# Small loads in SyncE's queue, and gate and up of four gated feed-forward stages made by columns

### What does this kernel compute?

```python
def _swiglu(x, wg, wu, wd):
    return (jax.nn.silu(x @ wg) * (x @ wu)) @ wd
# relu stage: f = square(relu(h @ w_ff1)) @ w_ff2
# first mixer, in part:
def spatial_gating(z, ln_g, ln_b, w_s, b_s):
    u, v = jnp.split(z, 2, axis=-1)
    v = layer_norm(v, ln_g, ln_b)
    ...
    mixed = jnp.einsum('hts,bcshd->bcthd', w, v) + b_s.T...
    return u * mixed.reshape(Bn, S, A_WIDTH)
```

### What does the change do?

1. The 14 small loads and a table, 1.28 MB on GpSimd's queue before, are issued by SyncE after the memory tokens and chunk 3, ahead of chunk 4; the gating unit's mixing comes one step later in the plan.
2. In the four gated stages, gate and up of blocks 1 to 4 (of 0 to 5) are made in column form. The transposes of these blocks are left out. Gate and up use the same four PSUM banks in turn.
3. Because silu needs the scaled gate, the tokens' scales are spread once per stage over a tile by a new word `R`: VectorE spreads them over columns, TensorE transposes two tiles, ScalarE copies them out. The scale of up is applied after the down product.

```diff
-BLOCK_GLU = ("ga{b} s T{a} gb{b} G{b}.0 G{b}.1 s ua{b} s ub{b} H{b}.0 H{b}.1 s da{a} s db{a} s ")
-LAST_GLU = ("ma5.0 T4 ma5.1 s mb5.0 G5.0 H5.0 mb5.1 G5.1 H5.1 s da4.0 T5 db4.0 d5.0 ")
+FIRST_GLU = "ga1.0 R T0 gb1.0 Y1.0 ga1.1 s gb1.1 Y1.1 s ua1 s ub1 Z1.0 Z1.1 s da0 s db0 s "
+BLOCK_GLU = "ga{b} s gb{b} Y{b}.0 Y{b}.1 s ua{b} s ub{b} Z{b}.0 Z{b}.1 s da{a} s db{a} s "
+LAST_GLU = ("ma5.0 ma5.1 s mb5.0 G5.0 H5.0 mb5.1 G5.1 H5.1 s da4.0 T5 db4.0 d5.0 ")
...
-             "taps4 K3 s mix taps5 Va0 s mix_raw taps6 Vb0 s taps7 Va1 s Vb1 s mix_out q0 conv_mean s conv_sq "
+             "taps4 K3 s taps5 Va0 mix s mix_raw taps6 Vb0 s taps7 Va1 s Vb1 s mix_out q0 conv_mean s conv_sq "
...
-ROW_BLOCKS = {"relu": 0, "glu0": 6, "glu1": 6, "glu2": 6, "glu3": 6}
+ROW_BLOCKS = {kind: (0, 1) if kind == "relu" else (0, 5) for kind in FFN}
...
                 if c == 3:
                     load_mem()
-                    sp.dma_start(tab[:, P:TABLE_COLS], table[:, P:TABLE_COLS]).then_inc(tab_in, 16)
+                if c == 4:
+                    load_small()
...
-                    pool.dma_start(dst, src).then_inc(small_in, 16)
+                    sp.dma_start(dst, src).then_inc(small_in, 16)
...
+                elif word.name == "Y":
+                    act.wait_ge((half_used, used)[t], AT_CHUNK[kind, "gb", b] + 1)
+                    act.wait_ge(hraw_done, TT * (beta - 1) + t + 1)
+                    act.copy(gate[:, t, :].rearrange("p (a s) -> p a s", a=2), ps[:, pair, 256:512]).then_inc(low_out, 1)
+                    act.wait_ge(gate_scaled, 8 * (FFN.index(kind) - 1) + 2 * (b - 1) + t + 1)
+                    act.activation(gate[:, t, :], gate[:, t, :], ACT.Silu).then_inc(gate_done, 1)
...
+                if word.name in "YZ":
+                    to = (gate if word.name == "Y" else hraw)[:, t, :]
+                    total, first = to.rearrange("p (a s) -> p a s", a=2), ps[:, 4 + 2 * t:6 + 2 * t, 0:256]
+                    ...
+                    dve.tensor_tensor(total, first, total, ALU.add).then_inc(sum_done, 1)
+                    dve.wait_ge(sum_done, count)
+                if word.name == "R":
+                    for i in range(TT):
+                        dve.wait_ge(r_pre, TT * (word.at + 1) + i + 1)
+                        dve.tensor_scalar(scale_in[:, i * P:i * P + P], ident, 0.0, rstd[:, k + i:k + i + 1],
+                                          ALU.mult, ALU.add).then_inc(scale_spread, 1)
...
+                elif word.name == "Y":
+                    dve.wait_ge(scale_out, FFN.index(kind))
+                    dve.tensor_tensor(total, total, scale_row.rearrange("p (a s) -> p a s", a=1).broadcast_to([P, 2, S]),
+                                      ALU.mult).then_inc(gate_scaled, 1)
...
+                        dve.tensor_tensor(to, to, gate[:, t, :], ALU.mult).then_inc(hraw_done, 1)
...
+                for pair in halves_of(word):
+                    if first and is_up:
+                        pe.wait_ge(sum_done, sums_count(kind, b, 0, pair))
+                    elif first and b - 1 not in ROW_BLOCKS[kind]:
+                        pe.wait_ge(sum_done, sums_count(kind, b - 1, 1, pair))
...
+                    for j in (2 * pair, 2 * pair + 1):
+                        o, cols = ps[:, 4 + j, :], slice(j * P, j * P + P)
+                        for i in range(4):
+                            k = 4 * last + i
+                            pe.matmul(o, wh[:, i, cols], h_both[:, :, k, :], start=first and i == 0, stop=False)
+                            ins = pe.matmul(o[:, 0:256], wl[:, i, cols], hT[0][:, k, :], start=False, stop=last and i == 3)
+                    finish(ins, word, pair)
...
+            def spread_scales(kind):
+                for t in range(TT):
+                    pe.wait_ge(scale_spread, TT * (FFN.index(kind) - 1) + t + 1)
+                    ins = pe.transpose(ps[:, 0, t * P:t * P + P], scale_in[:, t * P:t * P + P], ident)
+                ins.then_inc(scale_turned, 1)
```

More of the change, by code:

```diff
@@ L72 @@
             "ub0.1 H0.1 s ")
-BLOCK_GLU = ("ga{b} s T{a} gb{b} G{b}.0 G{b}.1 s ua{b} s ub{b} H{b}.0 H{b}.1 s da{a} s db{a} s ")
-LAST_GLU = ("ma5.0 T4 ma5.1 s mb5.0 G5.0 H5.0 mb5.1 G5.1 H5.1 s da4.0 T5 db4.0 d5.0 ")
-GLU = HEAD_GLU + "".join(BLOCK_GLU.format(a=b - 1, b=b) for b in range(1, 5)) + LAST_GLU
+FIRST_GLU = "ga1.0 R T0 gb1.0 Y1.0 ga1.1 s gb1.1 Y1.1 s ua1 s ub1 Z1.0 Z1.1 s da0 s db0 s "
+BLOCK_GLU = "ga{b} s gb{b} Y{b}.0 Y{b}.1 s ua{b} s ub{b} Z{b}.0 Z{b}.1 s da{a} s db{a} s "
+LAST_GLU = ("ma5.0 ma5.1 s mb5.0 G5.0 H5.0 mb5.1 G5.1 H5.1 s da4.0 T5 db4.0 d5.0 ")
+GLU = HEAD_GLU + FIRST_GLU + "".join(BLOCK_GLU.format(a=b - 1, b=b) for b in range(2, 5)) + LAST_GLU
 HEAD_RELU = ("ua0.0 add1 s ub0.0 gain1 s ua1.0 turn1 sq1 ub1.0 G0.0 H0.0 ua0.1 s ub0.1 G0.1 H0.1 s ua1.1 T0 s "
              "ub1.1 G1.0 H1.0 G1.1 H1.1 s da0 s db0 T1 s ")
-BLOCK_RELU = "ua{b} s ub{b} C{b}.0 C{b}.1 s da{a} s db{a} s "
+BLOCK_RELU = "ua{b} s ub{b} Z{b}.0 Z{b}.1 s da{a} s db{a} s "
 RELU = (HEAD_RELU + "".join(BLOCK_RELU.format(a=b - 1, b=b) for b in range(2, 7)) +
-        "ua7 s ub7 C7.0 C7.1 s da6.0 db6.0 da7.0 db7.0 ")
+        "ua7 s ub7 Z7.0 Z7.1 s da6.0 db6.0 da7.0 db7.0 ")
 HEAD_QK = ("qa0.0 add1 s qb0.0 gain1 s sq1 rq0.0 ka0.0 turn1 kb0.0 tq0.0 rk0.0 qa0.1 s qb0.1 tk0.0 rq0.1 s ka0.1 "
@@ L118 @@
 N_NORMS = len(STAGES)
-BY_COLUMNS = 2
-ROW_BLOCKS = {"relu": 0, "glu0": 6, "glu1": 6, "glu2": 6, "glu3": 6}
+ROW_BLOCKS = {kind: (0, 1) if kind == "relu" else (0, 5) for kind in FFN}
 TURN_HALVES = {"turn": (0, 1), "turna": (0,), "turnb": (1,)}
@@ L178, with turns_before, gates_before, sums_count @@
           for kind in ("cross", "diff", "near")}
+def turns_before(kind, b):
+    return 2 * FFN.index(kind) + ROW_BLOCKS[kind].index(b)
+def gates_before(kind, b):
+    return b if kind == "relu" else 2 + 6 * (FFN.index(kind) - 1) + b
+def sums_count(kind, b, up, t):
+    if kind == "relu":
+        return 2 * (b - 2) + t + 1
+    return 12 + 16 * (FFN.index(kind) - 1) + 4 * (b - 1) + 2 * up + t + 1
 QK0 = {"cross": 0, "diff": 2, "near": 6}
@@ L302, in build @@
         eps_col = sb("eps_col", [P, 1])
-        row_sq = sb("row_sq", [P, TT, 2])
+        late = sb("late_scale", [P, TT, 2])
+        scale_row, scale_in = qT[:, 0, :], qT[:, 1, :]
         first_gain, ones = t1[0:1, 0, :], vv[0:1, 0, 0:P]
@@ L329, in build @@
             sem(n) for n in ("gate_done", "hraw_done", "hid_turned", "hid_hi_done", "hid_lo_done"))
-        low_out, sum_done, row_sq_set = sem("column_low_sums_out"), sem("column_sums_done"), sem("row_squares_set")
+        low_out, sum_done, gate_scaled, late_set = (
+            sem(n) for n in ("column_low_sums_out", "column_sums_done", "column_gates_scaled", "late_scale_set"))
+        scale_spread, scale_turned, scale_out = (sem(n) for n in ("scale_spread", "scale_turned", "scale_row_out"))
         s_ready, m_ready, e_ready, p_ready, t_ready, pt_ready, o_ready, o_hi, o_lo = (
@@ L418, in column_tiles @@
             return slice(4 * (b % 2) + 2 * t, 4 * (b % 2) + 2 * t + 2)
-        def sums_before(b, t):
-            return TT * (b - BY_COLUMNS) + t + 1
         def norm_at(word):
@@ L481, in load_mem, with load_small @@
                 sp.dma_start(mem_rows, w["mem"][0].rearrange("(t p) d -> p t d", p=P)).then_inc(mem_in, 16)
+            def load_small():
+                sp.dma_start(tab[:, P:TABLE_COLS], table[:, P:TABLE_COLS]).then_inc(tab_in, 16)
+                small = [
+                    (ws_raw, w["w_s"][0].rearrange("h t s -> t h s")),
+                    (par_rows[0:62, :], w["w_dw"][0].rearrange("k (i p) -> (k i) p", p=P)),
+                    (par_rows[62:64, :], w["b_dw"][0].rearrange("(i p) -> i p", p=P)),
+                    (par_rows[64:66, :], w["conv_gn_g"][0].rearrange("(i p) -> i p", p=P)),
+                    (par_rows[66:68, :], w["conv_gn_b"][0].rearrange("(i p) -> i p", p=P)),
+                    (sub_gain[:, :], row_bcast(w["diff_subln_2"][0], P)),
+                    (ln_g, row_bcast(w["gate_ln_g"][0], 256)),
+                    (ln_b, row_bcast(w["gate_ln_b"][0], 256)),
+                    (lam_rows[:, :, :].rearrange("p a b -> p (a b)"), row_bcast(w["diff_lambda_2"][0, 0], 256)),
+                    (dist, table[:, TABLE_COLS:TABLE_COLS + 512])]
+                bs = w["b_s"][0]
+                for odd in range(2):
+                    for c in range(TT):
+                        small.append((b_mix[64 * odd:64 * odd + 64, :, c * P:(c + 1) * P],
+                                      bass.AP(bs.tensor, bs.offset + odd * P, [[0, 64], [2 * P, 2], [1, P]])))
+                assert len(small) == N_SMALL
+                for dst, src in small:
+                    sp.dma_start(dst, src).then_inc(small_in, 16)
             def source(kind, name, digit):
@@ L596, in _ @@
                     pre_root(n, t)
-                if n == 0:
-                    load_small()
             pool.wait_ge(small_in, 16 * N_SMALL)
@@ L698, in norm_word @@
```

(131 more changed lines are left out.)

### What does the profiler show before the change?

The page is one execution under the profiler, slowest core; times in us unless marked ns, Lnnn a source line. Parts: engine busy times, 40 slices in busy tenths (PEclk is TensorE's granted clock), DMA queues, the critical chain, the costliest instruction groups (busy, mean ns, idle before and its releaser), DMA issues.

```text
span 1400.6 us, 17063 instructions
## 1 busy us (share of the span) xinstructions
PE 1376.9 (98%) x6869; PEld 1145.4 (82%) x6869; DVE 821.4 (59%) x913; ACT 702.4 (50%) x912; POOL 158.3 (11%) x269
## 2 busy tenths in 40 slices
PE   7999999999999999999999999999999999999996
PEld 6988888888888888888788888888888877888885
DVE  5896746656566445665775445654456557655452
ACT  5647665544455343565763344453444666643341
POOL 3000101111011111110211110121161100000000
PEclk9999999999999999999999999999999999999998
DMA  9754444765548556554357565496555534555530
GB/s 328 248 173 151 136 161 146 240 202 186 193 158 261 187 188 199 173 189 146 128 167 235 194 187 185 164 253 200 185 186 176 194 121 137 178 199 194 194 122 31
DMA packets 120049, 255.31 MB, mean 182 GB/s; under 512 B 6491, under 2 KB 31330, under 8 KB 119970
## 3 DMA queue, kind: packets, MB, share of 16 engines
q1 hardware_dynamic: 115136, 249.71, 54.8%
q0 software_dynamic: 4688, 4.43, 1.1%
q10 hardware_dynamic: 146, 0.07, 0.0%
HBM read 253.14 MB, written 1.05 MB: 181 GB/s over the span
## 4 chain that ended last, share of the span: by engine, by line
PE 94%; DVE 2%; ACT 1%; DMA 1%; SPq 1%; issue 0%; DVEq 0%; POOL 0%; POOLq 0%; ACTq 0%
PE ps L1293 26%; PE ps L1295 26%; PE ps L1294 26%; PE ps L1579 3%; PE ps L1580 2%; PE ps L1614 1%; PE ps L1316 1%; PE ps L1353 1%; DMA big<-mem 1%; DVE w_lo L928 1%; PE ps L1306 1%; PE ps L1398 1%; PE ps L1281 1%; PE ps L1283 1%; PE ps L1282 1%; PE ps L1560 1%
## 5 line engine op out<-in xcount | busy, mean ns | idle before, releaser
L928 DVE TENSOR_TENSOR w_lo<-raw,w_hi 128x2048 fp32r<-128x2048 f32 x225 | 515.8, 2296 | 383.0 <-ACT w_hi L654 382.5
L654 ACT CAST w_hi<-raw 128x2048 fp32r<-128x2048 f32 x225 | 428.3, 1910 | 371.7 <-PE ps L1295 345.2
L1293 PE MATMUL ps<-w_hi,hT 128*128 128x512 f32 (+1 forms) x1008 | 394.1, 391 | 0.0
L1295 PE MATMUL ps<-w_hi,hT 128*128 128x512 f32 (+1 forms) x1008 | 388.0, 385 | 0.0
L1294 PE MATMUL ps<-w_lo,hT 128*128 128x512 f32 (+1 forms) x1008 | 387.3, 384 | 0.0
L1293 PE MATMUL ps<-w_hi,yT_hi 128*128 128x512 f32 x640 | 252.7, 395 | 0.7 <-DVE yT_lo L1177 0.7
L1295 PE MATMUL ps<-w_hi,yT_lo 128*128 128x512 f32 x640 | 249.6, 390 | 0.0
L1294 PE MATMUL ps<-w_lo,yT_hi 128*128 128x512 f32 x640 | 249.2, 389 | 0.0
L1295 PEld LDWEIGHTS ps<-w_hi,hT 128*128 128x128 f32 x1008 | 189.4, 188 | 38.3
L1293 PEld LDWEIGHTS ps<-w_hi,hT 128*128 128x128 f32 x1008 | 189.5, 188 | 37.6 <-issue 1.2
L1294 PEld LDWEIGHTS ps<-w_lo,hT 128*128 128x128 f32 x1008 | 189.7, 188 | 35.5 <-issue 0.2
(11 more groups left out here) (193 smaller groups left out, 1183.3 us busy)
## 6 DMA issues: line engine op xcount, KB each, us to landing
raw<-ffn_wd SPq DMA_DIRECT2D x44, 1024.0 KB, 5.2
raw<-ffn_wg SPq DMA_DIRECT2D x40, 1024.0 KB, 6.0
raw<-ffn_wu SPq DMA_DIRECT2D x40, 1024.0 KB, 5.6
raw<-w_ff SPq DMA_DIRECT2D x32, 1024.0 KB, 5.7
raw<-diff_w_in SPq DMA_DIRECT2D x12, 1024.0 KB, 5.1
raw<-na_w_in SPq DMA_DIRECT2D x12, 1024.0 KB, 5.2
raw<-w_in SPq DMA_DIRECT2D x10, 1024.0 KB, 5.2
raw<-w_xkv SPq DMA_DIRECT2D x8, 1024.0 KB, 11.0
```

The costliest lines, as they stand in the source:

```text
L654: act.copy(hi_part(c), raw[:, c % NRAW, :]).then_inc(hi_done, 1)
L928: dve.tensor_tensor(lo_part(c), raw[:, c % NRAW, :], hi_part(c), ALU.subtract).then_inc(lo_done, 1)
L1293: pe.matmul(o, hi, wh[:, i, cols], start=first and i == 0, stop=False)
L1295: ins = pe.matmul(o, lo, wh[:, i, cols], start=False, stop=last and i == len(tiles) - 1)
```

### How long did it take before?

| | before |
|---|---|
| median of three runs | 1402.2 us |
| the profiled execution | 1402.36 us |
| its span | 1400.6 us |
| TensorE busy | 1376.9 us (98%) |
| VectorE busy | 821.4 us (59%) |
| ScalarE busy | 702.4 us (50%) |
| GpSimd busy | 158.3 us (11%) |
| mean granted TensorE clock | 0.996 |

### What was predicted before the run?

The prediction took TensorE to bound the kernel, busy for 1376.9 of 1400.6 us. Its terms, 0 + 1 - 3.5, gave about 1399 us, 8 times in 10 between 1393 and 1405.

### Did it help?

The kernel needs nearly the same time, 0.34% more.

The changed kernel takes 1406.95 us (median of 10 runs, 1405.31 to 1407.58), the kernel before 1402.04 us (1399.98 to 1403.89): a ratio of 1.0034, with a 95% interval of 1.0024 to 1.0044. It is slower, by about 4.9 us. The profiled execution has a span of 1405.5 us, against 1400.6 us before.

A forecast was written before the change was run, and what follows sets the result against it.

The forecast's parts named there:

- The spread: Gated stages: 1 us allowed for TensorE waiting where scales are spread, as VectorE first finishes a chunk's low part.
- Columns against rows: Gated stages' TensorE work: 11 us more for gate and up, 12.6 us of transposes gone, 1.2 us added; near zero.
- The rival by the banks: Gate and up exchanging banks: TensorE waits 0.5 us in each of 16 blocks, early gain lost; about 1408 us; slower overall 0.17.
- The early loads: Kernel start: mem lands some 3.5 us sooner, stall and perhaps 1.5 us of half clock go; 3.5 us counted after give-back.

### Why was the prediction wrong?

The main cause of the slower time is a wait of TensorE at the new word that spreads the tokens' scales: 2.0 us in each of four gated stages, 7.9 us in all, because VectorE does the spread only after it has split a chunk of weights, a step of 2.28 us. With that one VectorE step moved some 13 us earlier, into an idle stretch, and nothing else changed, the kernel took 1396.34 us in place of 1406.95 us. The kernel before took about 1402 us; the prediction was 1399 us, between 1393 and 1405.

- **The spread: the term that failed.** The prediction allowed 1 us "for TensorE waiting at the spread, where VectorE first finishes a chunk's low part", for all four stages. It named the right place and the right mechanism, and sized it wrongly by a factor of eight: 7.9 us were measured. The trace of the kernel before had the numbers, in glu0's timeline:

```profile
428.03 0.39 PE L1293 MATMUL ps<-w_hi,hT 128*128 128x512 f32 x1
...
430.38 2.28 DVE L928 TENSOR_TENSOR w_lo<-raw,w_hi 128x2048 fp32r<-128x2048 f32 x1
```

  TensorE begins the gate of block 1 at 428.03 us. In the new plan the spread's transposes follow after half a chunk, some 2.8 us (a quarter of the 11.3 us that the prediction worked out for two chunks in columns), so at about 430.85 us. VectorE's split there ends at 430.38 + 2.28 = 432.66 us, and the spread comes behind it. That is a wait of at least 1.8 us a stage, 7 us in all, before the spread itself is counted.

- **The clock behind the wait: not foreseen.** In the profile of the changed kernel the granted clock fell below 1.00 right after one of the four waits, for about 3.4 us at 1.2 GHz: 1.7 us more. With the columns alone, without the early loads (1413.47 us), it fell after two of the four. With the spread done early neither the wait nor the lower clock is there, and the stage in question, the third of the four, took 186.45 us in place of 190.49 us. The Trainium skill, "TensorE: Matmul & The Clock Gate", section "What's actually happening", says that the chip's watch on activity runs freely and does not start with the kernel. Equal waits of 2.0 us, of which only some are followed by the lower clock, agree with that; no run here shows what decides which.

- **Columns against rows: right.** The prediction weighed 11 us more for gate and up in columns against 12.6 us of transposes and 1.2 us for the spread's own, and put TensorE's sum near zero. A steady block with its down product takes 33.50 us in columns and 33.53 us in rows with transposes; gate and up take 22.60 us of it, or 11.30 us each, where 11.3 us were forecast. With the spread done early, the four gated stages together are within 0.3 us of the row form.

- **The rival by the banks: did not happen.** The prediction's strongest way to a slower time was that gate and up, which share four PSUM banks, make TensorE wait in each block. No such wait is in the trace; the slower time came from another place, the spread. That this rival's 1408 us lies near the measured time is luck.

- **The early loads: right in kind, too small.** Behind the memory tokens (mem) in one queue, the small loads let mem land 9.8 us after its issue in place of 15.52 us: 5.7 us sooner where 3.5 us were reckoned. The relu stage's first column block starts 6.3 us earlier, where the prediction counted 3.5 us. Three items gone from the trace nearly make that up: TensorE's stall of 3.3 us, the lower clock behind it (0.83 over 10 us, worth 1.7 us), and a wait of 1.1 us for VectorE at the gating unit's mixing, which the prediction did not count. The mixing now comes one step later, and VectorE is done with its input earlier; which of the two removed that wait no run separates. With the loads and the mixing moved, and nothing else, the kernel took 1394.65 us against 1402.35 us. The prediction deducted a part because VectorE was full up to 100 us. Nothing was given back, for VectorE's work, too, had waited for mem: it stood idle for 6.55 us ahead of mem's normalised rows before and for 1.41 us after, and from 80 to 100 us it is busy for 16.75 us where it was 19.69. The Trainium skill, "DMA: Bandwidth & Descriptors", section "Issuing engines are not separate DMA queues", says that loads from different engines end on the same DMA engines and interleave. mem's two landing times, 15.52 us with the small loads on GpSimd's queue and 9.8 us with them behind it on its own, agree.

- **The sum.** Measured in the traces: -6.3 us for the start, +4 x 2.4 us for the gated stages (the wait of 2.0 us and some 0.4 us around it, which goes with it when the spread is early), +1.7 us for the clock: +5.0 us, and the spans differ by 4.9 us. With the spread hidden, at 1396.34 us, the forecast of 1399 us errs by 2.7 us the other way: the start was sized 2.8 us too small.

### What carries over to other kernels?

When a change makes the bottleneck engine wait for a small new step on another engine, find in the trace what that engine does just before it: here a step of 0.48 us behind a split of 2.28 us, which VectorE does in the order of its plan, cost TensorE 2 us. Put such a step, whose inputs are ready early, into an idle stretch of its engine well ahead of the use. A consumer with only half a chunk of work in front of it (2.8 us here) has no slack for a split that starts 2.4 us into it.

### What did the runs show of the hardware?

- Waits of TensorE of the same length (2.0 us) were followed by a lower granted clock in one of four cases in one profile and in two of four in another; each time for about 3.4 us. The stages with it were 1.3 to 1.7 us longer than without.
- The same first product's eight 128x256 matmuls ran in 1.04 us in one profile and in 1.87 us in another, although the granted clock of 10 to 20 us reads 1.00 in both. Runs of two different kernels fall near the same two times, 1394.5 and 1396.4 us, and by the profiles 1.5 of these 1.7 us arise at the start. A difference of that size between medians of four runs can come from there; the lengths of the stages tell the rest.
